# Expert rows of a decoder step: four tile orders instead of two, and a new dealing of a tile's rows to partitions

### What does this kernel compute?

```python
def hmoe(h, w_grp, w_exp, w_ein, w_eout):          # N = 320 tokens, D = 1024, 4 groups of 8 experts
    def route_mix(t):
        p_grp = softmax(t @ w_grp); g_sel = argmax(p_grp); g_w = max(p_grp)
        le_g = (t @ w_exp) of the chosen group
        top_v, top_i = top_k(softmax(le_g), 2);    top_v = top_v / sum(top_v)
        ...
        hid = einsum('nd,edf->nef', t, w_ein)       # 1024 x 512 per expert
        a, b = split(hid)
        act = silu(a) * b * combine
        return einsum('nef,efd->nd', act, w_eout)   # 256 x 1024 per expert
```

### Which lines change?

It consists of three edits. **The order of tiles** goes by the two lowest bits of p: 64 is added for odd p//2, and, for the pairs 3 to 15, 32 for odd p. The heavy expert's first block so lies in partitions 0 to 31, 32 to 63, 64 to 95 or 96 to 127 for p mod 4 = 0, 1, 2, 3. **The row's slot** in `slot_of` follows with two more integer instructions: the first mask now takes both bits of p, and a second number, `swapi`, is the remainder of p//4 by 4; by exclusive or with the slot's two lowest bits it changes, every four pairs, which of four groups the first row goes to. **The dealing** inside a block of 32 is another: slots 0 to 3 now lie in its partitions 0, 8, 16, 24, slots 4 to 7 in 1, 9, 17, 25, and so on (for `swapi` 0).

```diff
             def tiles_of(p):
 
-                turn = CAP * (p % 2)
+                turn = CAP * (p // 2 % 2)
                 if 3 <= p < PAIRS:
+                    turn ^= 32 * (p % 2)
                     return [(r ^ turn, 32, r // HEAVY) for r in range(0, P, 32)]
                 return [(turn, CAP, 0), (CAP - turn, CAP, 1)]
...
-            lowi, highi, turni = whole_i[:, 0:8], whole_i[:, 8:16], whole_i[:, 16:24]
+            lowi, highi, turni, swapi = (whole_i[:, 8 * k:8 * k + 8] for k in range(4))
 
             def slot_of():
 
-                ve.tensor_scalar(turni, index[:, :], 1, CAP, ALU.logical_shift_right, ALU.bitwise_and)
+                ve.tensor_scalar(turni, index[:, :], 2, 96, ALU.logical_shift_right, ALU.bitwise_and)
+                ve.tensor_scalar(swapi, index[:, :], 9, 3, ALU.logical_shift_right, ALU.bitwise_and)
                 link(ve.tensor_scalar(lowi, index[:, :], P - 1, None, ALU.bitwise_and))
                 link(ve.tensor_tensor(lowi, lowi, turni, ALU.bitwise_xor))
+                link(ve.tensor_tensor(lowi, lowi, swapi, ALU.bitwise_xor))
...
-    c[:, C_PLACE:C_PLACE + P] = (r // 32 * 32 + r % 4 * 8 + r % 32 // 4)[None, :]
+    c[:, C_PLACE:C_PLACE + P] = (r // 32 * 32 + r % 8 * 4 + r % 32 // 8)[None, :]
```

### What did one profiled run look like?

How to read it: one execution, slowest core, us unless ns; L and a number is a source line. 1 busy time by engine, 2 the same in 40 slices (tenths; PEclk the granted TensorE clock), 3 DMA queues, 4 the chain that set the end, 5 groups by cost and what they waited for, 6 DMA issues and landing times.

```text
span 759.7 us, 12425 instructions
## 1 busy us (share of the span) xinstructions
PE 692.7 (91%) x4598; PEld 384.4 (51%) x4598; DVE 288.3 (38%) x897; ACT 171.9 (23%) x410; POOL 84.4 (11%) x127
## 2 busy tenths in 40 slices
PE   0999999999999999899998999999999997878884
PEld 0766666558665665454555676574333322222332
DVE  1653333610102787665531232486411211111246
ACT  0214344112101564332241001421110101100102
POOL 3001000003400343110000000011212121112000
PEclk9999999999999999999999999999999999999997
DMA  9999986717344963999999991518999999999961
GB/s 301 427 405 358 407 310 230 304 51 274 112 166 167 363 248 114 328 353 373 392 391 386 421 421 50 232 60 314 420 418 419 417 420 416 420 419 419 420 217 69
DMA packets 57939, 236.07 MB, mean 311 GB/s; under 512 B 9108, under 2 KB 16029, under 8 KB 42836
## 3 DMA queue, kind: packets, MB, share of 16 engines
q1 hardware_dynamic: 49700, 218.41, 73.4%
q0 software_dynamic: 6592, 15.39, 5.6%
q10 hardware_dynamic: 1584, 1.44, 0.6%
HBM read 230.52 MB, written 19.14 MB: 329 GB/s over the span
## 4 chain that ended last, share of the span: by engine, by line
PE 68%; SPq 13%; DMA 10%; DVE 5%; issue 3%; ACT 1%; POOLq 1%; POOL 0%; DVEq 0%
PE bank L611 14%; SPq L466 7%; PE bank L1138 6%; PE bank L1030 5%; PE bank L1014 5%; DMA arena<-in_w_eout 4%; SPq L485 4%; PE bank L658 3%; PE bank L542 3%; PE bank L738 2%; PE bank L1160 2%; PE bank L563 2%; PE bank L962 2%; PE bank L572 2%; PE bank L875 2%
## 5 line engine op out<-in xcount | busy, mean ns | idle before, releaser
L1138 PE MATMUL bank<-arena 128*32 128x512 f32 (+1 forms) x928 | 116.4, 603 | 15.1 <-DMA arena<-in_w_ein 13.9
L611 PE MATMUL bank<-arena 128*128 128x320 f32 x384 | 106.6, 433 | 1.0 <-DVE arena L1518 1.0
L611 PEld LDWEIGHTS bank<-arena 128*128 128x128 f32 x384 | 71.6, 189 | 35.5 <-issue 6.4
L1138 PEld LDWEIGHTS bank<-arena 128*32 128x32 f32 (+1 forms) x928 | 32.4, 114 | 87.5 <-issue 66.7
L1160 PE MATMUL bank<-arena 128*32 128x512 f32 (+1 forms) x464 | 58.3, 595 | 7.0 <-DMA arena<-in_w_eout 6.6
L1994 DVE COPY arena<-bank 128x512 f32<-128x512 f32 x14 | 9.7, 691 | 106.5 <-PE bank L1101 106.5
L1455 ACT ACTIVATE arena<-bank 128x256 f32<-128x256 f32 x16 | 6.2, 386 | 153.6 <-PE bank L1138 153.6
L563 PE MATMUL bank<-arena 128*128 128x256 f32 x64 | 17.2, 425 | 20.3 <-DMA arena<-in_cmp_pages 20.3
L1160 PEld LDWEIGHTS bank<-arena 128*32 128x32 f32 (+1 forms) x464 | 15.7, 112 | 38.6 <-issue 30.0
L1270 ACT ACTIVATE arena<-bank 32x320 f32<-32x320 f32 x60 | 25.8, 430 | 41.7 <-PE bank L611 41.1
L1030 PE MATMUL bank<-arena 128*128 128x320 f32 x128 | 35.0, 432 | 0.0
(11 more groups left out here) (413 smaller groups left out, 1008.0 us busy)
## 6 DMA issues: line engine op xcount, KB each, us to landing
arena<-in_w_ein SPq DMA_DIRECT2D x52, 1024.0 KB, 25.2
arena<-in_w_eout SPq DMA_DIRECT2D x26, 1024.0 KB, 26.7
arena<-in_w_ada SPq DMA_DIRECT2D x12, 2048.0 KB, 11.6
arena<-in_w_in SPq DMA_DIRECT2D x10, 2048.0 KB, 9.1
arena<-in_k_pages SPq DMA_DIRECT2D x64, 320.0 KB, 6.1
arena<-in_v_pages SPq DMA_DIRECT2D x64, 320.0 KB, 8.9
arena<-in_w_ein SPq DMA_DIRECT2D x3, 4096.0 KB, 22.1
arena<-in_w_eout SPq DMA_DIRECT2D x3, 2048.0 KB, 13.6
```

The source lines that it names most:

```text
L611: m = mm(banks[c % 4][:, 0:N], ring[q][:, k, P * (c % 4):P * (c % 4 + 1)], hT[:, k, :], start=(k == 0), stop=(k == KD - 1))
L1138: m = mm(banks[2 + p % 2][r:r + n, :], xeT[p % 2][:, k, r:r + n], wi2[p % 3][:, e, k, :], start=(k == 0), stop=(k == KD - 1))
```

### What were the times without the change?

| | before |
|---|---|
| median of 3 runs | 763.07 us (760.64 to 763.91) |
| the profiled execution: its time | 761.43 us |
| its span, first to last instruction | 759.7 us |
| PE, DVE, ACT, POOL busy | 692.7, 288.3, 171.9, 84.4 us |
| DMA, read and written | 230.52 MB and 19.14 MB |

### What happened to the run time?

Change in run time: +0.27%.

| | before | changed |
|---|---|---|
| median, 20 runs each | 762.90 us (759.95 to 767.73) | 764.83 us (762.08 to 767.89) |
| ratio | | 1.0027, 95% interval 1.0014 to 1.0039 |
| the profiled execution: time, span | 761.43, 759.7 us | 765.86, 764.2 us |

The changed kernel is 0.27% slower, about 2 us, where 2.2 us were forecast. A second set of 12 runs of it, in a later job against 29 of before, gave 1.0000 within its interval (0.9997, 0.9976 to 1.0017). So the end-to-end time alone hardly resolves this change, and most of what follows rests on larger doses of the same thing and on a stretch inside the profiles.

What follows compares the result with a forecast made beforehand. The busiest of 16 DMA engines was taken to end the expert part. Its 14 more rows at 0.157 us add 2.2 us, other terms nothing: 763.07+2.2 = 765.3 us, 0.3% slower, range 762.0 to 768.3, chance 0.60.

Steps and rivals of the forecast that it cites:

- What bounds the part: Expert part: weight stream fills the DMA queues (share 1.02); the busiest of the 16 DMA engines ends it.
- The layout: Row transfers: each engine serves four neighbouring partitions in one block of 32 and the four 32 further on; change adds 2.2 us.
- The price: Row packets on the busiest engine: 0.157 us each, 0.185 for the range; 14 more rows make 2.2 us.
- the busiest engine has 84 before and 98 after: Count of rows, gathers of pairs 3 to 15 and scatters of pairs 0 to 13, on the engine taken to end last.
- Rival A: Expert part's end: an engine with few rows is already last and gains 24 to 39; +5.0 us, 768.1 us; chance 0.13.
- Rival C: Expert part's end: the last engine has extra load and loses rows; up to 2.2 us earlier, 760.9 us; chance 0.07.
- B: Expert part: no effect, the spread is absorbed because SyncE waits for buffers anyway; 763.1 us; chance 0.15.
- D: Row transfers: eight neighbouring partitions per engine, busiest engine 108 rows before, 78 after; 4.7 us less, 758.4 us; chance 0.05.
- The signs: Expert part's end: last output weights some 2 us after 730.0, sum near 739.7 us, DMA share falling earlier and trailing longer.
- VectorE: `slot_of`: two more instructions, run twice, 0.28 us each time, covered by idle times of 0.62 and 4.01 us; so nothing.
- The cover of the last scatter: Pair 13's scatter, 7.57 us, grows by about 0.9 us, hidden because the `y_rows` loads stand behind later-landing weights.
- TensorE: Pairs' input matmuls: new tile order costs zero; ends 0.05 us a pair either way, 0.3 us over five pairs.

Runs made afterwards that it cites:

- x_half: Against before: no dealing (`C_PLACE` is `r`) and no turn, all heavy experts starting in partitions 0 to 31; ratio 1.0121, stretch 200.1 us.
- y_e8: Against before: `C_PLACE` is `r ^ 64`, `turn` is `CAP`; 158 rows on the engine of partitions 64 to 67 and 96 to 99; ratio 1.0095.
- x_ident: Against before: no dealing, slot r lies in partition r (`C_PLACE` is `r`), old two orders kept; ratio 1.0065, stretch 196.3 us.
- y_e10: Against before: `C_PLACE` is `r ^ 72`, `turn` is `CAP`; 158 rows on the engine of partitions 72 to 75 and 104 to 107; ratio 1.0130.
- x_spread: Against before: old dealing, slot's three lowest bits exclusive-or p mod 8, turn by 64 for odd p//4; ratio 0.9965, stretch 190.4 us.
- y_e3: Against before: `C_PLACE` is `r ^ 12`, `turn` is 0; 158 rows on the engine of partitions 12 to 15 and 44 to 47; ratio 1.0112.
- n_after: The changed kernel run again with no edit; ratio to before 0.9997, stretch 193.2 us.

### Why was the prediction right, point by point?

**What bounds the part**: right. Every kernel moves the same bytes and keeps a DMA share of 1.02 up to 661 us. From 661 to 721 us it is 1.00 to 1.02, and 0.99 to 1.00 in the four with 158 rows on one engine, where some engines already run out of work. The large doses end clearly later.

**The layout**: right, and its tests are the doses: 73, 84, 98, 136 and 158 rows come in this order in the stretch (106 does not part from 98), where eight neighbours per engine would have put the changed kernel 4.7 us ahead of before, and x_half 17.0 us behind. The sign I named for it was badly chosen. I wrote that the gather of pair 1 would again send dozens of rows before its first small packet. The opposite happens:

```profile
DMA packets 69, 0.05 MB, mean 15 GB/s; under 512 B 60, under 2 KB 60, under 8 KB 67
...
q0 software_dynamic: 67, 0.03, 6.6%
```

```profile
DMA packets 81, 0.10 MB, mean 26 GB/s; under 512 B 60, under 2 KB 60, under 8 KB 79
...
q0 software_dynamic: 79, 0.08, 11.4%
```

These are the windows from 511.0 to 514.6 us and to 515.0 us: 60 small packets come first, with 7 rows, and then no small one up to 515.0 us. I had overlooked that the new `slot_of` moves pair 1 by 32, so that its rows lie in partitions 32 to 62 (all but 47 and 55), 64 and 96 to 127. The four partitions that each engine serves first are then empty for fifteen engines, and the sixteenth begins with the row of partition 64. Fifteen times four is 60, just what the layout of four and four gives. With eight neighbours, seven engines would have had nothing but empty slots, 56 of them and seven signals, so 63 small packets. The prediction also puts the eight neighbours down to the Trainium skill's section "Specifications". That row gives only the number eight, which both layouts have; that the eight are neighbours was my reading of it.

**The price**: the sum came out (2.2 us forecast, 1.9 to 2.4 in the stretch, 0.27% in the first runs and nothing in the second), but partly by luck, if the account that follows holds: a term too small and a price too high, of opposite sign. The step that was mis-sized is then "the busiest engine has 84 before and 98 after": the last engine is not the one with most rows. The engine of partitions 72 to 75 lags by 3.4 us behind that of 64 to 67, worth 3.4/0.157 = 22 rows. With its 79 rows it stands at 101 in the kernel before. Count from there, and most doses close: x_half and y_e8 158-101 = 57 rows, 8.9 us (8.8 and 8.5 in the stretch); x_ident 136-101 = 35, 5.5 us (5.0); y_e10, from which the lag is taken, 158+22-101 = 79, 12.4 us (11.9); x_spread, where this engine has 73 rows, -6, -0.9 us (-0.9 and -0.8). Only y_e3 stays off, 10.1 for 8.9. By rows alone x_half would be 11.6 and x_ident 8.2.

The two kernels with the new dealing stay off this account. The changed kernel gives the lagging engine 98 rows, 19 more and 3.0 us, against the 1.9 to 2.4 measured. The dealing alone has 101 there, 22 more and 3.5 us, against 2.3 to 2.6. They lie 0.6 to 1.2 us below it, and why is open. A simpler one does nearly as well: no lag in the kernel before, and 0.12 us a row instead of 0.157. It gives 1.7 us for the changed kernel, 2.6 for the dealing alone, 6.2 for x_ident and 8.9 for x_half and y_e8, and misses x_ident and the lag of y_e10 and y_e3. So the price is known only as 0.12 to 0.16 us a row, and which engine ends the kernel before is not shown. The 22 rows come from two profiles, each uncertain by some 0.7 us; which property of the engine makes the lag no run tells.

**Rival A**, an engine with a load of its own is last, is half true by the first account: it is, but its rows rise by 19 and not by 24 to 39. **Rival C** (it loses rows) falls with the stretch, and **B** (no effect) with the large doses; at the size of this change the second set of runs alone could not refute it. **D** falls with the layout.

**The signs**: the last output weights were to land some 2 us after 730.0 us, and landed at 734.2 and, in n_after, 731.0. The two profiles differ that much because the falls of the clock and the parts ahead moved the start of pair 3. Counted from that start, the landing is at 183.1 us before and at 186.0 and 185.8 us after.

**VectorE**: as forecast. In the timeline of the changed kernel the extra instructions stand at 502.70 and 503.17, and the waits behind are still there (0.77 and 5.20 us against 0.62 and 4.01):

```profile
502.62 0.17 DVE L2021 TENSOR_SCALAR whole_tiles<-expert_rows 80x8 int32<-80x8 int32 x1
502.70 0.16 DVE L2022 TENSOR_SCALAR whole_tiles<-expert_rows 80x8 int32<-80x8 int32 x1
...
503.17 0.16 DVE L2025 TENSOR_TENSOR whole_tiles<-whole_tiles 80x8 int32<-80x8 int32 x1
...
511.08 0.16 DVE L2081 TENSOR_SCALAR arena<-bank 128x3 f32<-128x3 f32 x1 [0.77 <-PE bank L1087]
...
529.30 0.43 DVE L2003 COPY arena<-bank 128x256 f32<-128x256 f32 x1 [5.20 <-PE bank L1150]
```

**The cover of the last scatter**: it takes 7.57 us as before, so it did not grow by the 0.9 us or so expected; it would have been hidden anyway. The gathers of the changed kernel have a median of 9.9 us to landing, against 10.0.

**TensorE**: right, x_order, which has the four orders alone, pays nothing in the stretch.

### What carries over to other kernels?

When a queue of large transfers fills all DMA engines, count the packets of the small indirect transfers per engine, not in all: the part ends with its last engine, and a bad dealing costs time at equal bytes. Find out which partitions share an engine before dealing rows to them; an indirect transfer with known empty slots shows it, by what it sends first. And where a change is worth less than 0.5%, make its cause three to five times larger and read one stretch inside the profile, since a part that has nothing to do with it may move by as much. Before calling such a part unexplained, compare the granted clock of the two executions there.

### What did the runs show of the hardware that I had not expected?

The same 158 row packets cost 8.5 us on the engine of partitions 64 to 67 and 11.9 us on that of partitions 72 to 75 (1.0095 and 1.0130 in the runs): two engines of one core differ by some 3 us in a stream of 190 us. And two executions of the same kernel can differ by 3 us before pair 3 begins (545.2 and 548.3 us), 1.5 us of it in one group of 32 matmuls that took 7.09 us at a granted clock of 1.00 and 8.55 where it was 0.64 and 0.51. The other 1.6 us lie ahead of that group, and I did not trace them.
